# Score products of two 64-row components issued in alternation instead of one component after the other

## The edit

Inside `scores` of the second block the loop over the two components becomes the innermost one: for each half m of the queries and each set of keys, the product of component 0 is followed at once by that of component 1. The products, their operands, the PSUM banks that they write, the waits and the semaphore increment are the same.

```diff
-                    for comp in range(2):
-                        r = slice(64 * comp, 64 * comp + 64)
-                        for m in range(NT):
-                            x = X[2 * comp + m]
-                            last = pe.matmul(x[:, 0:T], qkT2[r, h, m * P:(m + 1) * P], kcs[r, h, :], start=True, stop=True)
-                            if nk == 4:
-                                last = pe.matmul(x[:, T:2 * T], qkT2[r, h, m * P:(m + 1) * P], qkT2[r, h, T:2 * T], start=True, stop=True)
+                    for m in range(NT):
+                        q_of = [qkT2[64 * comp:64 * comp + 64, h, m * P:(m + 1) * P] for comp in range(2)]
+                        for keys, cols in ((kcs[:, h, :], slice(0, T)), (qkT2[:, h, T:2 * T], slice(T, 2 * T)))[:nk // 2]:
+                            for comp in range(2):
+                                r = slice(64 * comp, 64 * comp + 64)
+                                last = pe.matmul(X[2 * comp + m][:, cols], q_of[comp], keys[r, :], start=True, stop=True)
                     last.then_inc(S["sc_ps"], 1)
```

## The program it belongs to

```python
def _diff_attention(q, k, v, lam):        # q, k: (B, L, ATT_HEADS, 2, ATT_HD = 64)
    ...
    def block(qq):
        s = jnp.einsum('bqhcd,bkhcd->bhcqk', qq, k).astype(jnp.float32) * scale
        p = jax.nn.softmax(s, axis=-1)
        a = p[:, :, 0] - lam * p[:, :, 1]
        return jnp.einsum('bhqk,bkhe->bqhe', a.astype(v.dtype), v)
```

## Where the time went without the edit

| what | before |
|---|---|
| time, median of 3 timed executions | 2798.1 us (2796.71 to 2798.58) |
| span of the profiled execution | 2795.8 us |
| TensorE (PE) busy | 2713.2 us, 97% of the span |
| VectorE (DVE) busy | 1924.5 us, 69% |
| ScalarE (ACT) busy | 1449.3 us, 52% |
| mean granted TensorE clock | 0.992 of full speed |
| TensorE's part of the chain that ended last | 82% (VectorE 9%, issue 5%) |
| score products with context keys, L1145 | 192 instructions, 41.0 us busy |
| score products with own keys, L1147 | 128 instructions, 30.2 us busy |

### Profiler output for the unedited kernel

How to read it: one execution, slowest core, us unless ns; L and a number is a source line. 1 busy time by engine, 2 the same in 40 slices (tenths; PEclk the granted TensorE clock), 3 DMA queues, 4 the chain that set the end, 5 groups by cost and what they waited for, 6 DMA issues and landing times.

```text
span 2795.8 us, 35069 instructions
## 1 busy us (share of the span) xinstructions
PE 2713.2 (97%) x12580; PEld 2146.8 (77%) x12580; DVE 1924.5 (69%) x2683; ACT 1449.3 (52%) x1934; POOL 112.3 (4%) x163
## 2 busy tenths in 40 slices
PE   7999999999999999999999999999999999999998
PEld 6888888888666666666578887788887788888876
DVE  5655656556566666676768785759996756688865
ACT  5544545445555555565655565444556444445653
POOL 0000000000000000010020000010000000200000
PEclk9999999999999999999999999999999999999999
DMA  7555555555587787897876456655444676554454
GB/s 241 170 188 166 180 170 169 176 172 174 184 283 271 258 286 245 292 316 248 299 243 190 160 166 226 230 187 176 149 136 150 227 257 195 182 171 142 144 170 161
DMA packets 375389, 569.66 MB, mean 204 GB/s; under 512 B 18602, under 2 KB 203274, under 8 KB 371274
## 3 DMA queue, kind: packets, MB, share of 16 engines
q1 hardware_dynamic: 367738, 531.45, 57.5%
q0 software_dynamic: 7504, 36.19, 3.9%
HBM read 559.15 MB, written 8.42 MB: 203 GB/s over the span
## 4 chain that ended last, share of the span: by engine, by line
PE 82%; DVE 9%; issue 5%; DMA 2%; ACT 2%; DVEq 0%; SPq 0%; POOL 0%; ACTq 0%
PE acc L420 23%; PE acc L422 23%; PE acc L421 22%; PE aux L948 5%; DVE w_lo L408 3%; PE aux L1172 1%; DVE cacc L2327 1%; DMA raw<-in_w_mod 1%; ACT w_hi L400 1%; DVE sm L2259 1%; PE aux L1296 1%; PE aux L1145 1%; DMA xr_s<-c_mid 1%; DMA xr_s<-x_mid 1%; PE aux L960 1%
## 5 line engine op out<-in xcount | busy, mean ns | idle before, releaser
L408 DVE TENSOR_TENSOR w_lo<-raw,w_hi 128x1024 fp32r<-128x1024 f32 x1000 | 1215.3, 1230 | 666.6 <-ACT w_hi L400 664.5
L400 ACT ACTIVATE w_hi<-raw 128x1024 fp32r<-128x1024 f32 x1000 | 1033.9, 1058 | 848.1 <-PE acc L422 829.3
L420 PE MATMUL acc<-w_hi,h_hi 128*128 128x512 f32 x2240 | 895.5, 400 | 16.8 <-DVE w_lo L408 9.1
L422 PE MATMUL acc<-w_hi,h_lo 128*128 128x512 f32 x2240 | 877.6, 392 | 0.0
L421 PE MATMUL acc<-w_lo,h_hi 128*128 128x512 f32 x2240 | 877.1, 392 | 0.0
L420 PEld LDWEIGHTS acc<-w_hi,h_hi 128*128 128x128 f32 x2240 | 423.2, 189 | 122.5 <-issue 22.7
L422 PEld LDWEIGHTS acc<-w_hi,h_lo 128*128 128x128 f32 x2240 | 423.1, 189 | 91.2
L421 PEld LDWEIGHTS acc<-w_lo,h_hi 128*128 128x128 f32 x2240 | 423.9, 189 | 84.7
L420 PE MATMUL acc<-w_hi,u_hi 128*128 128x512 f32 x800 | 318.8, 398 | 7.9 <-DVE w_lo L408 5.3
L422 PE MATMUL acc<-w_hi,u_lo 128*128 128x512 f32 x800 | 312.1, 390 | 0.0
L421 PE MATMUL acc<-w_lo,u_hi 128*128 128x512 f32 x800 | 312.0, 390 | 0.0
(11 more groups left out here) (348 smaller groups left out, 2063.6 us busy)
## 6 DMA issues: line engine op xcount, KB each, us to landing
raw<-in_w_in SPq DMA_DIRECT2D x632, 512.0 KB, 4.4
raw<-in_w_mod SPq DMA_DIRECT2D x192, 512.0 KB, 4.9
raw<-in_w_out SPq DMA_DIRECT2D x96, 512.0 KB, 4.9
raw<-in_w_rnn_out SPq DMA_DIRECT2D x32, 512.0 KB, 4.9
raw<-in_w_o SPq DMA_DIRECT2D x32, 512.0 KB, 5.2
raw<-in_w_attn_out SPq DMA_DIRECT2D x16, 512.0 KB, 4.9
xr_s<-x_mid POOLq DMA_DIRECT2D x4, 1024.0 KB, 12.9
xo<-x_mid POOLq DMA_DIRECT2D x4, 1024.0 KB, 8.0
```

Of the source, the lines that this page charges most:

```text
L400: act.activation(w_hi[:, n % NSPLIT], raw[:, slot, (n % 2) * SK:(n % 2) * SK + SK], ACT.Copy).then_inc(hi_ready, 1)
L408: dve.tensor_tensor(w_lo[:, n % NSPLIT], raw[:, slot, (n % 2) * SK:(n % 2) * SK + SK], w_hi[:, n % NSPLIT].bitcast(F32), ALU.subtract).the ...
L420: pe.matmul(acc[pair][m][:, :], a_hi[:, k0 + k, tok], w_hi[:, s, k], start=b, stop=False)
L422: last = pe.matmul(acc[pair][m][:, :], a_lo[:, k0 + k, tok], w_hi[:, s, k], start=False, stop=e)
```

## Expected

It took TensorE, busy for all of a 53 us stretch of the head loop, as the bound. Savings of 0.87 us for each of 16 heads, 13.9 us, less some 0.9 us, gave 2798.1 - 13.0 = 2785.1 us, range 2781 to 2792.

## Timing with the edit

About level: a run takes 0.18% less time than it did.

| what | before | after |
|---|---|---|
| time, median of 20 timed executions each | 2797.3 us (2793.16 to 2804.21) | 2792.28 us (2789.18 to 2796.29) |
| ratio after to before, 95% interval | | 0.9982 (0.9976 to 0.9988) |
| profiled execution: its own time, its span | span 2795.8 us | 2793.09 us, span 2791.4 us |
| TensorE (PE) busy | 2713.2 us | 2699.2 us |
| VectorE (DVE) busy | 1924.5 us | 1923.0 us |

The kernel became 5.0 us faster, 0.18% (0.12% to 0.24%). TensorE is busy for 14.0 us less. So the change took the work off TensorE, and most of that did not reach the end.

The account below looks back on a forecast made before the run.

Parts of the forecast that it names:

- The overlap of the two row halves: Main-stream heads with eight products: six slots, 2.89 us, as only component 0's end and component 1's start overlap; alternating, four, about 2.0 us.
- TensorE looks some two products ahead: Score products in the old order: TensorE looks only about two products ahead, so four in a head fit, eight do not.
- The context stream gains nothing: Context-stream heads: eight instructions start within 0.76 us, so all four products overlap already and nothing is gained.
- The sum of the saving: Main-stream heads with eight products: 0.87 us saved for each of 16 heads, 13.9 us.
- A microsecond less on TensorE comes off the end nearly whole: Loop over heads: TensorE busy for all of 53 us, VectorE 49.1 us, so TensorE savings reach the end nearly whole.
- The tails: Ends of streams: waits there, and moments where VectorE sets the pace, together lose some 0.9 us of the 13.9 us.
- The way to a slower end: Score products: changing row half each time stops next weights loading, losing all overlap; about 21 us more, 2819 us; slower: 0.04.

## Afterwards

### Why the prediction was right in its direction and wrong in its size

The prediction was 2785.1 us, 13.0 us faster, with a range of 2781 to 2792 us. The median is 2792.28 us, 5.0 us faster than the 2797.3 us of before, and just outside the range. Faster by over 0.2% was given 0.88; the measured 0.18% (0.12% to 0.24%) lies at that bound and more likely under it.

**The main cause of the outcome.** Each of the 16 heads with eight score products takes 0.96 us less of TensorE (1.93 us instead of 2.89 us from its first score product to the next weight product), 15.4 us in all. Only 6 of them, three of eight in each main stream, pass it on to the end: 5.9 us. For four of eight, TensorE then waits for `w_lo` from VectorE instead, and the one of eight in a stream's tail returns nothing either. In the main streams' hardware loop a ring through VectorE takes 57.08 us an iteration in both kernels, longer than TensorE's own work, which is 56.6 us in the old order and 54.7 us in the new. These two figures are the iterations of kernels in which VectorE has 5.8 us less work (30 of its 31 convolution taps on a quarter of the columns). Between those two kernels the new order gained 12.65 us in place of 5.0 us, and each of the first seven heads of each stream paid 0.96 us. The same relief in the old order alone moved the time by a ratio of 0.9993 (0.9982 to 1.0004).

**The overlap of the two row halves: right.** The prediction read from the trace of before that only the end of component 0 and the start of component 1 ran side by side, six slots where four would do, and expected 2.0 us a head. It is 1.93 us. Its guess that TensorE looks some two products ahead fits: with two products of one component, then two of the other, a head took 2.03 us. The Trainium skill, "TensorE: Matmul & The Clock Gate", Part 3, says that matmuls on different row groups of the array run at the same time, and the starts of the pairs here, 7 ns apart, agree. It also says there that matmuls are strict FIFO and start in program order. Here the measurement differs: in the kernel before, the second component's first product started at 1928.96, ahead of the first component's last one at 1929.39, which comes earlier in the program. The lines alone show it: four instructions of the products with context keys start ahead of the first component's second product with its own keys, and two of the four belong to the other component.

**The context stream gains nothing: right.** Its heads took 1.07 us before and after.

**The sum of the saving: its per-head term was a little small.** 0.87 us forecast, 0.96 us measured, for 16 heads 15.4 us instead of 13.9 us.

**A microsecond less on TensorE comes off the end nearly whole: this step failed.** The prediction took TensorE as the bound because it was busy for all of a 53 us stretch, and VectorE as having room because it worked 49.1 us of it; it allowed 0.9 us of loss. Three things were misread.

First, VectorE's other 4 us were not room. In a loop iteration of 57.08 us in the kernel before it works 51.8 us and waits 2.7 us for its own taps and 1.9 us for `w_hi`; those waits belong to its sequence and do not shrink when TensorE is quicker.

Second, the ring through VectorE already set the pace of the loop, by 0.44 us, which a busy time of 57.0 of 57.08 us on TensorE doesn't show. In the kernel before, TensorE started piece 13 of the iteration 54 ns after its `w_lo` was done, having lost 0.37 us there, the same 54 ns as in the changed kernel after a wait of 1.1 us. The iteration is 57.08 us before and after; TensorE's own work in it went from 56.6 to 54.7 us.

Third, the stretch that was read (1887 to 1940 us) lies in iterations 0 and 1 of the stream, where VectorE still has `w_lo` ready ahead, and the first two heads did pay in full. At piece 13 `w_lo` was done 2.5 us ahead in iteration 0, 0.6 us ahead in iteration 1 and 54 ns ahead in iteration 2 (products at 1922.33, 1976.71 and 2033.81 us). The stretch was taken for all 16 heads. With the new order in the hardware loop alone, four of its heads alternate in each stream, three returned nothing and the last 0.98 us.

**The tails: the direction of the loss was right, and it was larger.** The eighth head of a stream returns nothing, with or without the relief. VectorE gets to that head's maxima only after the layer norm and a `w_lo`, 4 us behind the last score product:

```profile
2663.09 1.29 DVE L2455 TENSOR_TENSOR tcy<-tcy,lnb 128x512 f32<-128x512 f32 x2
2664.30 1.22 DVE L408 TENSOR_TENSOR w_lo<-raw,w_hi 128x1024 fp32r<-128x1024 f32 x1
2665.52 1.23 DVE L2461 TENSOR_TENSOR tcy<-tcy,lnsig 128x1024 f32<-128x1024 f32 x1
2666.66 2.48 DVE L2258 TENSOR_REDUCE sm<-aux 128x1 f32<-128x512 f32 x4
```

This is VectorE's timeline of the changed kernel (start, length); the score products of this head began at 2660.66 and ended by 2662.59. So an earlier end of the scores only lengthens TensorE's wait ahead of the products with V, from 2.94 to 3.73 us. That the layer norm's place on VectorE is the cause is read from this timeline and was not tested by itself.

**The way to a slower end, a row half that changes at every product undoing even the old overlap: it did not happen.** Each pair starts within 7 ns.

**What stays open.** The ring by which an iteration keeps 57.08 us (piece 13, products with V, copy, squares, `w_hi`, `w_lo`, VectorE's 14 pieces) is read from the trace. The two kernels with less VectorE work show that this work counts in it; that the squares ahead of `w_hi` count as well was not tried.

### What to carry to other kernels

Before counting a saving on the busiest engine, look at the second busiest in one period of the loop, and add to its work the waits inside its own sequence; if the sum comes near the period, as 56.4 of 57.08 us did here, the second engine may set the pace, and a saving on the busiest is then worth nothing. A sign of it without any wait listed is an engine that starts only tens of nanoseconds after its input is done, at the same piece in each iteration. Read that in the steady iterations, not in the first ones, where buffers filled ahead hide it. Products on different halves of the rows overlapped here when they stood within about two products of each other; such an order cost nothing, and what is left to relieve is the other engine's work.

### What the runs showed of the hardware that was not expected

A matmul on the idle 64 rows can start ahead of earlier matmuls in the program that still wait for the other 64. In the kernel before, the second component's first instruction started at 1928.962, when three instructions of the first component (1929.172, 1929.388, 1929.604) had not. With four products of a component in a row the first half of them ran alone, with two in a row (the context stream, and the main stream with two products of one component, then two of the other) nothing did. In no case seen were more than three waiting instructions overtaken; which start belongs to which component is worked out from their spacing, and the limit itself was not tested further.

Alternating products start 6 to 7 ns apart. Each leaves two instructions, and from the second on a pair of instructions starts 216 ns after the last one, so two 64-row float32 products of 256 columns take the time of one, 0.43 us.
